# Fourth layer of a two-block model: the output written with tokens in rows, and the gated unit's norm weight and bias applied behind the mixing

## The chip, the cores and the metric

The kernel runs on one core of a Trainium2 chip. The metric is the device time of one execution in microseconds (us). The engines named below are PE (matrix products), DVE and POOL (elementwise work), ACT (functions of one input, copies) and SP (issues DMAs). PE's results land in eight banks of 128x512 numbers.

## The reference, cut to what matters

The program runs a first block and then four layers, each `x = x + rmsnorm(branch(h))`. The change lies in the fourth layer, the gated unit, and in what follows it, the end of the program:

```python
def sgu_branch(h, w_in, ln_g, ln_b, w_s, b_s, w_out):
    uv, z = jnp.split(h @ w_in, [2 * SGU_WIDTH], axis=-1)
    u, v = jnp.split(jax.nn.gelu(uv), 2, axis=-1)
    v = layernorm(v, ln_g, ln_b).reshape(bsz, L // SGU_CHUNK, SGU_CHUNK, SGU_GROUPS, SGU_GROUP_DIM)
    w = jnp.where(tril[None], w_s, 0.0)
    s = jnp.einsum('gts,bnsgc->bntgc', w, v) + b_s.T[:, :, None]
    return (u * s * jax.nn.silu(z)) @ w_out

    x = x + rmsnorm(y, post_norm[i])        # second_block, each layer
```

There are 512 tokens, 1024 channels, chunks of 128 tokens and 16 groups of 64 channels. Since `w` is applied along tokens and the norm's weight and bias belong to channels, the mixing of `g * n + b` equals `g * mix(n) + b * rowsum(w)`.

## The kernel before

Activations lie with channels in partitions: a tile is 128 channels by 512 tokens, and 1024 channels make KD = 8 tiles. An fp32 product is made of three faster ones: each operand is split into a high and a low part, and `Core.product` (lines 486 to 488) issues high by high, low by high and high by low, each over 512 columns. Weights come from memory as slabs of 16 blocks of 128x128 in a ring. ACT copies a slab into `ring_high` (line 443) and DVE takes the difference into `ring_low` (line 448). `split_high` and `split_low` place that work: when the tile that ends a slab is full in its bank, the slab two further on is split. In the stage below this falls to every second tile.

Each engine has one queue and works it in the order in which the stages were written. The stages that matter here are these.

- `stage_tokmajor` makes v with tokens in partitions (TC = 4 tiles of 128 tokens).
- `stage_sgu` makes the eight z tiles on PE. DVE meanwhile takes statistics of v, and then goes through a loop over the z tiles. For i below 4 it normalises one token tile of v and multiplies by the norm's weight and adds its bias, both repeated over all partitions in `L.LG` (lines 3698 to 3700). At i = 4 it masks `L.W` (line 3702). In every pass it does `split_low`, then empties the bank (`times_root`, line 1589), then multiplies the gate of the tile before into u (`factor`, line 3684). After its z tiles PE mixes (line 3738): for each of eight channel tiles 4 chunks by 2 groups of 64 channels, into banks 4 to 7, used twice. DVE adds the bias `L.BS` (line 3717), multiplies by u (line 3720), ACT makes the high part (line 3028) and DVE the low part (line 3032).
- `gated_output` multiplies by the output weights: four output tiles together in banks 3 to 6, over k as the low parts become ready, then four more one by one. ACT squares each output tile and copies it (lines 1307, 3109), DVE sums the squares (line 1330), and PE adds them over partitions with a matrix of ones (lines 1336 and 1345).
- `stage_finish` takes the root on ACT (line 1367), its reciprocal on DVE (line 1426), scales eight tiles (line 1430), adds them to x, alternately on DVE and POOL (line 1416), and SP stores each tile (line 3802).

## Time and profile before

| What | us |
|---|---|
| median of 3 runs | 2144.12 (2143.81 to 2145.57) |
| the profiled execution | 2148.43 |
| its span | 2146.3 |
| PE busy in the span | 1979.9 (92%) |
| DVE busy | 1337.9 (62%) |
| ACT busy | 862.5 (40%) |
| POOL busy | 466.7 (22%) |

PE is the engine that is busy nearly always, so the places to look at are those where it is not. A table of busy times by stretch finds them, the timeline of the engines in such a stretch tells in which order things happen there, and the groups by line tell what one instruction takes. In a timeline row the first number is the start and the second the duration, both in us. A record of PE lasts longer than the distance to the next, since products overlap in the pipeline; what one costs is the distance between starts. A full fp32 product of 512 columns leaves two records, a fast one leaves one.

### The profile page before, as it was taken

Reading aid. Unit: us, or ns where it says so; the run is one execution under the profiler, and the core shown is the slowest. Engines: PE = TensorE matmul, PEld = TensorE weight load, DVE = VectorE, ACT = ScalarE, POOL = GpSimd, SP = SyncE. Lnnn points to the kernel's source line nnn. Section 1 sums busy time; section 2 is a strip of 40 time slices with the busy share of each in tenths; the row PEclk is TensorE's granted clock in tenths of the full one; section 3 lists DMA queues with packets and bytes.
Section 4 is the critical chain, followed back from the end, with each engine's and each line's share of the span. In section 5 each row is a group of like instructions: output and inputs, shape, how many; then the busy total and the mean of one; then the engine's idle time right before and its main releaser. Section 6 shows DMA issues by size and latency. Waiting matters only on the chain.

```text
span 2146.3 us, 24904 instructions
## 1 busy us (share of the span) xinstructions
PE 1979.9 (92%) x9910; PEld 1556.6 (73%) x9910; DVE 1337.9 (62%) x1935; ACT 862.5 (40%) x1248; POOL 466.7 (22%) x393
## 2 busy tenths in 40 slices
PE   7798898999999999999999899988999999899986
PEld 5686776778567888768887676866777766578865
DVE  7997985636549236555557454677378477737474
ACT  5324566312278224422232343355352354434332
POOL 0574110535059403033300101011002010100001
PEclk9999999999999999999999999999999999999998
DMA  3234431234222434433556526211122210123211
GB/s 145 84 140 156 131 126 49 87 139 162 89 98 98 157 118 157 157 108 129 175 153 153 137 80 125 79 59 41 59 103 80 97 40 20 40 79 129 97 60 59
DMA packets 63890, 225.20 MB, mean 105 GB/s; under 512 B 14288, under 2 KB 31360, under 8 KB 43424
## 3 DMA queue, kind: packets, MB, share of 16 engines
q1 hardware_dynamic: 22896, 162.54, 21.9%
q0 software_dynamic: 19760, 45.83, 7.2%
q10 hardware_dynamic: 21120, 15.26, 3.2%
q8 instruction: 78, 1.28, 0.2%
q14 instruction: 36, 0.29, 0.0%
HBM read 208.72 MB, written 14.81 MB: 104 GB/s over the span
## 4 chain that ended last, share of the span: by engine, by line
PE 63%; DVE 11%; ACT 5%; issue 3%; ACTq 1%; DMA 1%; POOL 0%; DVEq 0%; POOLq 0%
PE bank L486 18%; PE bank L487 18%; PE bank L488 18%; PE bank L485 2%; DVE ring_low L448 2%; ACT ring_high L443 2%; PE bank L3421 1%; PE bank L3452 1%; ACTq L2596 1%; ACT swa_s L3313 1%; PE bank L621 1%; DVE lru_x L2028 1%; PE bank L2114 1%; DVE swa_s L3231 1%; PE bank L3437 1%
## 5 line engine op out<-in xcount | busy, mean ns | idle before, releaser
L486 PE MATMUL bank<-h_high,ring_high 128*128 128x512 f32 x1248 | 505.5, 405 | 47.0 <-DVE ring_low L448 13.9
L448 DVE TENSOR_TENSOR ring_low<-ring,ring_high 128x2048 fp32r<-128x2048 f32 x135 | 328.3, 2432 | 316.9 <-ACT ring_high L443 316.5
L487 PE MATMUL bank<-h_low,ring_high 128*128 128x512 f32 x1248 | 491.7, 394 | 0.0
L488 PE MATMUL bank<-h_high,ring_low 128*128 128x512 f32 x1248 | 491.3, 394 | 0.0
L443 ACT ACTIVATE ring_high<-ring 128x2048 fp32r<-128x2048 f32 x144 | 275.3, 1912 | 431.4 <-PE bank L488 424.5
L486 PEld LDWEIGHTS bank<-h_high,ring_high 128*128 128x128 f32 x1248 | 238.2, 191 | 113.9 <-issue 52.4
L487 PEld LDWEIGHTS bank<-h_low,ring_high 128*128 128x128 f32 x1248 | 238.4, 191 | 52.7 <-issue 4.6
L488 PEld LDWEIGHTS bank<-h_high,ring_low 128*128 128x128 f32 x1248 | 237.7, 190 | 51.0
L448 POOL TENSOR_TENSOR ring_low<-ring,ring_high 128x2048 fp32r<-128x2048 f32 x9 | 44.4, 4929 | 375.1 <-ACT ring_high L443 375.1
L486 PE MATMUL bank<-gated_high,ring_high 128*128 128x512 f32 x256 | 104.1, 407 | 8.3 <-DVE sq L3717 5.0
L487 PE MATMUL bank<-gated_low,ring_high 128*128 128x512 f32 x256 | 102.2, 399 | 0.0
L488 PE MATMUL bank<-gated_high,ring_low 128*128 128x512 f32 x256 | 101.8, 398 | 0.0
L486 PEld LDWEIGHTS bank<-gated_high,ring_high 128*128 128x128 f32 x256 | 49.1, 192 | 22.3 <-issue 7.5
L486 PE MATMUL bank<-ring_high,h_high 128*128 128x512 f32 (+1 forms) x160 | 60.5, 378 | 3.5 <-ACT u_tok L2730 2.1
L1307 ACT ACTIVATE sq<-bank 128x512 f32<-128x512 f32 x32 | 19.3, 603 | 104.5 <-PE bank L488 104.5
L487 PE MATMUL bank<-ring_low,h_high 128*128 128x512 f32 (+1 forms) x160 | 59.6, 373 | 0.0
L488 PE MATMUL bank<-ring_high,h_low 128*128 128x512 f32 (+1 forms) x160 | 59.6, 372 | 0.0
L3563 ACT ACTIVATE mla_s<-mla_s,mla_st 128x128 f32<-128x128 f32 (+1 forms) x64 | 36.0, 563 | 58.3 <-DVE mla_st L3475 56.1
L487 PEld LDWEIGHTS bank<-gated_low,ring_high 128*128 128x128 f32 x256 | 48.9, 191 | 11.8 <-issue 1.0
L488 PEld LDWEIGHTS bank<-gated_high,ring_low 128*128 128x128 f32 x256 | 48.9, 191 | 11.4
L485 PE MATMUL bank<-lru_x,ring 128*128 128x512 f32 x112 | 50.0, 609 | 3.6 <-DVE lru_x L1903 3.6
L486 PE MATMUL bank<-xs_high,ring_high 128*128 128x512 f32 x128 | 50.9, 397 | 1.1 <-DVE ring_low L448 1.1
(528 smaller groups left out, 3857.7 us busy)
## 6 DMA issues: line engine op xcount, KB each, us to landing
ring<-slabs SPq DMA_DIRECT2D x149, 1024.0 KB, 4.8
acs_rows<-acs_rows POOLq DMA_DIRECT2D x16, 512.0 KB, 4.6
s_outputs<-s_ca POOLq DMA_DIRECT2D x4, 1152.0 KB, 5.6
x<-xT SPq DMA_DIRECT2D x2, 2048.0 KB, 8.3
exp_acs<-acs_rows POOLq DMA_DIRECT2D x16, 256.0 KB, 8.8
s_b<-s_br POOLq DMA_DIRECT2D x8, 512.0 KB, 4.4
s_rows<-s_powers POOLq DMA_DIRECT2D x16, 256.0 KB, 6.6
s_inputs<-s_w POOLq DMA_DIRECT2D x8, 512.0 KB, 3.0
```

The lines of the kernel that those rows point to most:

```text
L443: act.activation(self.ring_high[:, self.splits_before[s] % AHEAD, :], self.ring[:, s % RING, :], ACT.Copy)\
L448: dve.tensor_tensor(self.ring_low[:, s % RING, :], self.ring[:, s % RING, :], self.ring_high[:, self.splits_before[s] % AHEAD, :].bitcast( ...
L485: return pe.matmul(out, w, x, start=start, stop=stop)
L486: pe.matmul(out, w[0], x[0], start=start, stop=False)
L487: pe.matmul(out, w[0], x[1], start=False, stop=False)
L488: return pe.matmul(out, w[1], x[0], start=False, stop=stop)
L621: pe.matmul(C.bank[u.b][:, 0:n], C.ones[:], C.sq[:, i % 4, 0:n], start=(k == 0), stop=(k == len(grp) - 1)).then_inc(summed.sem, 1)
L2028: dve.tensor_tensor_scan(L.XL[:, m, :], L.R[:, m, :], q, 0.0, ALU.mult, ALU.add)\
L2114: mm = pe.matmul(C.bank[u.b][:], L.V[:, mt, a:a + P], L.PT[:, mt, :], start=(mt == 0), stop=(mt == 1))
L2596: act.dma_start(self.L.TZ[b % 2][16 * m:16 * m + 16, :, :], rows[:, :, 16 * m:16 * m + P])\
L3231: ins = dve.scalar_tensor_tensor(out=L.S[:, j % 2, n, e, lo:256], in0=C.bank[u.b][:, n % 2 * 256 + lo:n % 2 * 256 + 256], scalar=C.st[:, 1 ...
L3563: ins = act.activation(s, s, ACT.Exp, bias=st[:, 0, i:i + 1], accum_out=st[:, 1, i:i + 1])
```

## The change

The output is made with tokens in partitions. The slabs of the output weights are laid out in two halves of 512 channels. `stage_finish` now holds the output products: the parts of the gated tiles are the stationary operand and 512 columns of the slab the moving one, four token tiles together for the first half, and then for the second half in the order of the table `order`, so that token tiles end one after the other. ACT squares each bank and sums it along the row in the same instruction, DVE multiplies the bank by the norm's weight (repeated over partitions in `L.G`), and when both halves of a token tile are there the root, the reciprocal and two instructions `out * root + x` follow. x with tokens in rows is needed for that: PE transposes it in two times 16 blocks (`x_rows`) and ACT copies them out (`keep_rows`).

In `stage_sgu` DVE only normalises v. The norm's weight comes in when the mixing is read from its bank (`scalar_tensor_tensor` with `ln_g`). The bias times the row sums of `L.W` is added into `L.BS` before: PE makes the row sums after z tile 4 with four products of ones by `L.W`, into banks 4 and 5, and DVE reads them after z tile 5, in eight instructions. The mask of `L.W` moves from the fifth pass of DVE's loop to the third. The first 16 transposes stand behind z tile 5 on PE, the others behind z tile 7; all use banks 4 to 7.

```diff
--- before.py
+++ after.py
@@ -170,9 +170,8 @@
                 add("sgu_v", [("d_w_in", span(k * P), span(DM + half * 512 + j * P))])
     for m in range(KD):
         add("sgu_z", tile("d_w_in", KD, span(2 * DM + m * P)))
-    add("sgu_out", [("d_w_out", span(k * P), span(m * P)) for k in range(KD) for m in range(4)])
-    for m in range(4, KD):
-        add("sgu_out", tile("d_w_out", KD, span(m * P)))
+    for half in range(2):
+        add("sgu_out", [("d_w_out", span(k * P), span(half * 512 + j * P)) for k in range(KD) for j in range(4)])
 
 
 def weight_stream():
...
@@ -3652,11 +3651,28 @@
     C.pinned = (4, 5, 6, 7)
     tiles = [C.take_tile(KD) for _ in range(KD)]
     C.pinned = ()
+    row_sums = [C.take_given(4 + n) for n in range(2)]
+    L.x_uses = [C.take_given(4 + t) for _ in range(2) for t in range(TC)]
     banks = [C.take_given(4 + j % 4) for j in range(KD)]
     vn = C.reserve("vn", TC)
     sq = C.reserve("lnsq", 2)
     wm = C.reserve("wm", 1)
     gate = L.gate
+
+    def keep_rows(act, h):
+        for t, u in enumerate(L.x_uses[TC * h:TC * h + TC]):
+            C.full(act, u)
+            act.activation(L.XT[:, t, 512 * h:512 * h + 512], C.bank[u.b][:], ACT.Copy).then_inc(C.bank_read[u.b], 1)
+
+    def x_rows(pe, h):
+
+        pe.wait_ge(C.x_settled.sem, C.x_settled.at(KD - 1))
+        for t, u in enumerate(L.x_uses[TC * h:TC * h + TC]):
+            C.open(pe, u)
+            for k in range(4):
+                mm = pe.transpose(C.bank[u.b][:, k * P:(k + 1) * P], C.X[:, 4 * h + k, t * P:(t + 1) * P], C.ident[:])
+            mm.then_inc(C.bank_full[u.b], 1)
+
     with C.stage() as block:
         @block.sync
         def _(sp):
@@ -3668,8 +3684,13 @@
             act.activation(L.MV[:, :, 1:2], L.MV[:, :, 1:2], ACT.Sqrt, bias=C.eps[:]).then_inc(sq.sem, 1)
             for i, (u, _) in enumerate(tiles):
                 C.split_high(act, u)
+                if i == KD - 1:
+                    keep_rows(act, 1)
                 C.read(act, u)
                 act.activation(L.Z[:, i, :], L.Z[:, i, :], ACT.Silu).then_inc(gate.curve.sem, 1)
+                if i == 5:
+                    act.wait_ge(vn.sem, vn.at(TC - 1))
+                    keep_rows(act, 0)
             for j in range(KD):
                 gate.high_on_act(act, j)
 
@@ -3695,10 +3716,8 @@
                 if i < TC:
 
                     v = L.V[:, i, :]
-                    ln(dve.tensor_scalar(v, v, L.MV[:, i, 0:1], L.MV[:, i, 1:2], ALU.subtract, ALU.mult))
-                    ln(dve.tensor_tensor(v, v, L.LG[:, 0, :], ALU.mult))
-                    dve.tensor_tensor(v, v, L.LG[:, 1, :], ALU.add).then_inc(vn.sem, 1)
-                if i == TC:
+                    dve.tensor_scalar(v, v, L.MV[:, i, 0:1], L.MV[:, i, 1:2], ALU.subtract, ALU.mult).then_inc(vn.sem, 1)
+                if i == 2:
                     dve.tensor_tensor(L.W[:], L.W[:], C.mask[:].unsqueeze(1).to_broadcast([P, 16, P]), ALU.mult)\
                         .then_inc(wm.sem, 1)
                 C.split_low(dve, u)
@@ -3706,7 +3725,16 @@
                 times_root(dve, i, C.bank[u.b]).then_inc(C.bank_read[u.b], 1)
                 if i > 0:
                     factor(i - 1)
+                if i == 5:
+                    for n, w in enumerate(row_sums):
+                        C.full(dve, w)
+                        for j in range(4 * n, 4 * n + 4):
+                            ins = dve.scalar_tensor_tensor(out=L.BS[:, j, :], in0=C.bank[w.b][:, (j % 4) * P:(j % 4) * P + P],
+                                                           scalar=C.col("ln_b", j), in1=L.BS[:, j, :], op0=ALU.mult, op1=ALU.add)
+                            if j % 4 == 3:
+                                ins.then_inc(C.bank_read[w.b], 1)
             factor(KD - 1)
+            C.read(dve, row_sums[1])
             for j, u in enumerate(banks):
                 C.full(dve, u)
                 v = lambda ap: ap.rearrange("p (n t) -> p n t", n=TC)
@@ -3714,7 +3742,8 @@
                 s = C.sq[:, j % 4, :]
                 if j >= 4:
                     dve.wait_ge(gate.mul.sem, gate.mul.at(j - 4))
-                dve.tensor_tensor(v(s), v(C.bank[u.b][:]), b, ALU.add).then_inc(C.bank_read[u.b], 1)
+                dve.scalar_tensor_tensor(out=v(s), in0=v(C.bank[u.b][:]), scalar=C.col("ln_g", j), in1=b, op0=ALU.mult, op1=ALU.add)\
+                    .then_inc(C.bank_read[u.b], 1)
                 C.read(dve, u)
                 dve.wait_ge(gate.factor.sem, gate.factor.at(j))
                 dve.tensor_tensor(L.U[:, j, :], L.U[:, j, :], s, ALU.mult).then_inc(gate.mul.sem, 1)
@@ -3725,9 +3754,18 @@
         @block.tensor
         def _(pe):
             seen = set()
-            for t in tiles:
+            for i, t in enumerate(tiles):
                 C.gemm(pe, t, C.H.tiles(KD), seen)
-            pe.wait_ge(wm.sem, wm.at(0))
+                if i == 4:
+                    pe.wait_ge(wm.sem, wm.at(0))
+                    for n, w in enumerate(row_sums):
+                        C.open(pe, w)
+                        for e in range(2):
+                            mm = pe.matmul(C.bank[w.b][64 * e:64 * e + 64, :], C.ones[:, 0:64], L.W[:, 8 * n + e:8 * n + 8:2, :],
+                                           start=True, stop=True)
+                        mm.then_inc(C.bank_full[w.b], 1)
+                if i in (5, KD - 1):
+                    x_rows(pe, 0 if i == 5 else 1)
             for j, u in enumerate(banks):
                 C.open(pe, u)
                 for n in range(TC):
@@ -3748,9 +3786,12 @@
     L.Z = C.at("sgu_z", [P, KD, T], A + 32 * KB)
     L.W = C.at("sgu_w", [P, 16, P], A + 48 * KB)
     L.BS = C.at("sgu_bs", [P, KD, P], A + 56 * KB)
-    L.LG = C.at("sgu_ln", [P, 2, DM], A + 60 * KB)
     L.BN = C.at("sgu_bn", [P, TC, 2, 6], A + 68 * KB)
     L.MV = C.at("sgu_mv", [P, TC, 2], A + 69 * KB)
+    L.O = C.at("out", [P, TC, DM], A + 32 * KB)
+    L.SQ = C.at("out_sq", [P, 2 * TC, 512], A + 16 * KB)
+    L.XT = C.at("x_rows", [P, TC, DM], A + 60 * KB)
+    L.G = C.at("out_g", [P, DM], A + 76 * KB)
     hk = C.H.tiles(KD)
     entry = L.entry = Entry(C, last, 3)
     L.gelu = C.reserve("sgu_gelu", KD)
...
@@ -3778,29 +3819,105 @@
     return last
 
 
-def stage_finish(C, last):
-
-    st = C.reserve("stored", 16 * KD)
-    last.last_steps()
+def stage_finish(C, L):
+
+
+
+    st = C.reserve("stored", 16 * 2 * TC)
+    squared, rooted, scaled, ended, based = [C.reserve(f"end_{x}", n) for x, n in
+                                             (("squared", 2 * TC), ("root", TC), ("scaled", 2 * TC), ("tile", 2 * TC), ("base", 1))]
+    sums, base, root = lambda h, t: C.st[:, 2, TC * h + t:TC * h + t + 1], C.st[:, 3, 0:TC], C.st[:, 3, TC:2 * TC]
+    gate = L.gate
+    first = [C.take_bank() for _ in range(TC)]
+    rows, ends = [], []
+    for k in range(KD):
+        use = first[-1]
+        if k < KD - 1 and C.block_no % SLAB + 4 >= SLAB:
+            C.midway += 1
+            use = SlabSpent(C.midway)
+            ends.append((k, use))
+        rows.append(C.take_blocks(4, use))
+    second = [C.take_bank() for _ in range(TC)]
+    more = [C.take_blocks(4, second[-1]) for _ in range(KD)]
+    order = [(0, 0), (1, 0), (0, 4), (1, 4), (2, 0), (2, 4), (3, 0), (3, 4)]
+    cols = lambda h: slice(512 * h, 512 * h + 512)
     with C.stage() as block:
+        @block.sync
+        def _(sp):
+            C.load_slabs(sp, block.slabs)
+            for t in range(TC):
+                for h in range(2):
+                    sp.wait_ge(ended.sem, ended.at(2 * t + h))
+                    sp.dma_start(C.io["y"][:, t, cols(h)], L.O[:, t, cols(h)]).then_inc(st.sem, 16)
+            sp.wait_ge(st.sem, st.base + 16 * 2 * TC)
+
+        @block.tensor
+        def _(pe):
+            seen = set()
+
+            def product(u, t, k, row):
+                s, i = row[0]
+                C.wait_slab(pe, s, seen)
+                mm = C.product(pe, C.bank[u.b][:], tuple(x[:, t * P:(t + 1) * P] for x in gate.parts.tile(k)), C.block(s, i, 4),
+                               k == 0, k == KD - 1)
+                if k == KD - 1:
+                    mm.then_inc(C.bank_full[u.b], 1)
+                return mm
+
+            for u in first:
+                C.open(pe, u)
+            for k in range(KD):
+                pe.wait_ge(gate.low.sem, gate.low.at(k))
+                for t, u in enumerate(first):
+                    mm = product(u, t, k, rows[k])
+                if k in dict(ends):
+                    mm.then_inc(C.slab_spent, 1)
+            for t, k0 in order:
+                if k0 == 0:
+                    C.open(pe, second[t])
+                for k in range(k0, k0 + 4):
+                    product(second[t], t, k, more[k])
+
         @block.scalar
         def _(act):
-            last.on_act(act)
+            def square(h, t, u):
+                C.full(act, u)
+                act.activation(L.SQ[:, TC * h + t, :], C.bank[u.b][:], ACT.Square, accum_out=sums(h, t)).then_inc(squared.sem, 1)
+
+            act.activation(C.eps8[:, 5:6], C.eps[:], ACT.Sqrt)
+            for _, use in ends:
+                C.split_high(act, use)
+            C.split_high(act, first[-1])
+            for t, u in enumerate(first):
+                square(0, t, u)
+            for t, u in enumerate(second):
+                square(1, t, u)
+                act.wait_ge(based.sem, based.at(0))
+                act.wait_ge(squared.sem, squared.at(TC + t))
+                act.activation(root[:, t:t + 1], sums(1, t), ACT.Sqrt, bias=base[:, t:t + 1], scale=1.0 / DM).then_inc(rooted.sem, 1)
 
         @block.vector
         def _(dve):
-            last.on_dve(dve)
-
-        @block.gpsimd
-        def _(pool):
-            last.on_pool(pool)
-
-        @block.sync
-        def _(sp):
-            for k in range(KD):
-                last.done(sp, k)
-                sp.dma_start(C.io["yT"][:, k, :], C.X[:, k, :]).then_inc(st.sem, 16)
-            sp.wait_ge(st.sem, st.base + 16 * KD)
+            def scale(h, t, u):
+                C.full(dve, u)
+                dve.wait_ge(squared.sem, squared.at(TC * h + t))
+                dve.tensor_tensor(L.O[:, t, cols(h)], C.bank[u.b][:], L.G[:, cols(h)], ALU.mult).then_inc(scaled.sem, 1)
+
+            for _, use in ends:
+                C.split_low(dve, use)
+            C.split_low(dve, first[-1])
+            for t, u in enumerate(first):
+                scale(0, t, u)
+            dve.tensor_scalar(base, C.st[:, 2, 0:TC], 1.0 / DM, EPS, ALU.mult, ALU.add).then_inc(based.sem, 1)
+            for t, u in enumerate(second):
+                scale(1, t, u)
+                dve.wait_ge(rooted.sem, rooted.at(t))
+                C.vchain.link(dve, dve.reciprocal(root[:, t:t + 1], root[:, t:t + 1]))
+                for h in range(2):
+                    C.read(dve, L.x_uses[TC * h + t])
+                    dve.wait_ge(scaled.sem, scaled.at(TC * h + t))
+                    dve.scalar_tensor_tensor(out=L.O[:, t, cols(h)], in0=L.O[:, t, cols(h)], scalar=root[:, t:t + 1],
+                                             in1=L.XT[:, t, cols(h)], op0=ALU.mult, op1=ALU.add).then_inc(ended.sem, 1)
 
 
 def build(nc, io, upto=99):
...
```

On DVE, in the loop of `stage_sgu`, from z tile 5 to z tile 6: `sgu_z<-bank` empties a z tile, `sgu_u<-sgu_u,sgu_z` is `factor`, `sgu_bs<-bank` reads the row sums. Before:

```order
L448 TENSOR_TENSOR ring_low_53<-ring_52,ring_high_54 128x2048
L1589 TENSOR_TENSOR sgu_z_194<-bank,norm_root_72 128x512
L3684 TENSOR_TENSOR sgu_u_192<-sgu_u_192,sgu_z_194 128x512
L1589 TENSOR_TENSOR sgu_z_194<-bank,norm_root_72 128x512
L3684 TENSOR_TENSOR sgu_u_192<-sgu_u_192,sgu_z_194 128x512
```

And in the change:

```order
L447 TENSOR_TENSOR ring_low_53<-ring_52,ring_high_54 128x2048
L1588 TENSOR_TENSOR sgu_z_194<-bank,norm_root_72 128x512
L3705 TENSOR_TENSOR sgu_u_192<-sgu_u_192,sgu_z_194 128x512
L3732 SCALAR_TENSOR_TENSOR sgu_bs_196<-bank,cols_58,sgu_bs_196 128x128 x8
L1588 TENSOR_TENSOR sgu_z_194<-bank,norm_root_72 128x512
L3705 TENSOR_TENSOR sgu_u_192<-sgu_u_192,sgu_z_194 128x512
```

The eight reads of the row sums stand behind the split of a slab, the emptying of z tile 5 and a factor.

On PE, at the seam of z tile 5 and z tile 6 in the change (before, the last row of tile 5 is followed by the first of tile 6); `ident` and `x` mark the transposes:

```order
L485 MATMUL bank<-h_high_50,ring_high_54 128x512
L486 MATMUL bank<-h_low_51,ring_high_54 128x512
L487 MATMUL bank<-h_high_50,ring_low_53 128x512
L3673 MATMUL bank<-ident_60,x_49 128x128 x16
L485 MATMUL bank<-h_high_50,ring_high_54 128x512
```

Sixteen transposes now stand between the two tiles; the first four write bank 4 and the next four bank 5, which hold the row sums.

On DVE, the end of the program. Before, behind the sums of squares:

```order
L1426 RECIPROCAL root_57<-root_57 128x512
L1430 SCALAR_TENSOR_TENSOR sgu_z_194<-sgu_z_194,cols_58,root_57 128x512 x2
L1416 TENSOR_TENSOR x_49<-x_49,sgu_z_194 128x512
L1430 SCALAR_TENSOR_TENSOR sgu_z_194<-sgu_z_194,cols_58,root_57 128x512 x2
L1416 TENSOR_TENSOR x_49<-x_49,sgu_z_194 128x512
```

In the change, the last two token tiles:

```order
L3904 TENSOR_TENSOR out_199<-bank,out_g_202 128x512
L3915 RECIPROCAL st_63<-st_63 128x1
L3919 SCALAR_TENSOR_TENSOR out_199<-out_199,st_63,x_rows_201 128x512 x2
L3904 TENSOR_TENSOR out_199<-bank,out_g_202 128x512
L3915 RECIPROCAL st_63<-st_63 128x1
L3919 SCALAR_TENSOR_TENSOR out_199<-out_199,st_63,x_rows_201 128x512 x2
```

The reciprocal of 512 columns is replaced by one of one column for each token tile, and only the last tile's four instructions stand behind the last product.

## Rows read from the trace of the kernel before

**Rows 1.** Busy time by stretch: us, then PE, PEld, DVE, ACT, POOL, clock, DMA.

```profile
2017.20:2060.70 43.50, 43.50 (x193) 35.28 (x193) 38.25 (x43) 14.81 (x15) 0.00 (x0) 1.00 0.28 97
2060.70:2078.80 18.10, 9.39 (x128) 7.92 (x128) 15.81 (x23) 6.32 (x8) 0.00 (x0) 0.83 0.15 59
```

**Rows 2.** Timeline behind the last product, all engines: start, us, engine, line, operation.

```profile
2125.43 0.39 PE L488 MATMUL bank<-gated_high,ring_low 128*128 128x512 f32 x1
2125.85 0.60 ACT L1307 ACTIVATE sq<-bank 128x512 f32<-128x512 f32 x1 [5.26 <-PE bank L488]
...
2126.50 1.13 PE L1345 MATMUL bank<-sq,ones 128*128 128x512 f32 x2 [0.69 <-ACT sq L1307]
2127.67 0.69 ACT L1367 ACTIVATE root<-bank,eps 128x512 f32<-128x512 f32 x1 [0.73 <-PE bank L1345]
2128.39 3.35 DVE L1426 RECIPROCAL root<-root 128x512 f32<-128x512 f32 x1 [7.56 <-ACT root L1367]
2131.77 1.41 DVE L1430 SCALAR_TENSOR_TENSOR sgu_z<-sgu_z,cols,root 128x512 f32<-128x512 f32 x2
...
2142.13 1.58 POOL L1416 TENSOR_TENSOR x<-x,sgu_z 128x512 f32<-128x512 f32 x1 [1.35 <-DVE sgu_z L1430]
```

**Rows 3.** Timeline of PE at the gathered sum of squares.

```profile
2122.74 1.02 PE L1336 MATMUL bank<-root,ones 128*128 128x512 f32 x2
...
2123.83 0.39 PE L487 MATMUL bank<-gated_low,ring_high 128*128 128x512 f32 x1
```

**Rows 4.** Groups by line and shape: busy us, mean ns of one, idle before.

```profile
L3563 ACT ACTIVATE mla_s<-mla_s,mla_st 128x512 f32<-128x512 f32 x16 | 11.6, 723 | 1.2
L3563 ACT ACTIVATION_READ_ACCUMULATOR mla_s<-mla_s,mla_st 128x1 f32 x64 | 11.9, 186 | 0.0
L2140 DVE RECIPROCAL st<-st 128x1 f32<-128x1 f32 x16 | 2.5, 157 | 1.4 <-ACT probs L2158 1.2
L1502 DVE SCALAR_TENSOR_TENSOR x<-mla_out,cols,x 128x512 f32<-128x512 f32 x8 | 6.0, 746 | 0.0
L3231 DVE SCALAR_TENSOR_TENSOR swa_s<-bank,st,swa_bias 128x128 f32<-128x128 f32 x16 | 5.5, 345 | 1.3 <-DVE swa_y L3264 1.1 <-DVE swa_s L3271 0.2
L485 PE MATMUL bank<-lru_x,ring 128*128 128x512 f32 x112 | 50.0, 609 | 3.6 <-DVE lru_x L1903 3.6
```

**Rows 5.** Timeline from the last product of z tile 7.

```profile
2060.28 0.39 PE L488 MATMUL bank<-h_high,ring_low 128*128 128x512 f32 x1
2060.60 3.71 PE L3738 MATMUL bank<-sgu_w,sgu_v 128*64 128x128 f32 x64
...
2060.71 1.91 ACT L443 ACTIVATE ring_high<-ring 128x2048 fp32r<-128x2048 f32 x1
...
2062.65 2.29 DVE L448 TENSOR_TENSOR ring_low<-ring,ring_high 128x2048 fp32r<-128x2048 f32 x1 [2.06 <-ACT ring_high L443]
2064.86 0.68 DVE L1589 TENSOR_TENSOR sgu_z<-bank,norm_root 128x512 f32<-128x512 f32 x1
...
2066.85 0.68 DVE L3717 TENSOR_TENSOR sq<-bank,sgu_bs 128x512 f32<-128x512 f32 x1
```

**Rows 6.** Timeline of PE in the third layer, ten transposes in a row.

```profile
1732.38 1.31 PE L3437 MATMUL bank<-ident,mla_s 128*128 128x128 f32 x10
```

**Rows 7.** Busy time by stretch: a pause of PE and what follows; behind two other pauses.

```profile
1557.40:1561.50 4.10, 0.07 (x2) 0.06 (x1) 3.08 (x5) 1.41 (x2) 0.00 (x0) 0.90 0.54 226
1561.50:1567.50 6.00, 6.00 (x14) 4.72 (x15) 5.22 (x9) 3.86 (x4) 0.00 (x0) 0.50 0.00 1
...
1926.00:1929.30 3.30, 3.27 (x8) 2.62 (x9) 3.05 (x5) 1.34 (x2) 0.00 (x0) 0.50 0.02 5
...
2078.90:2083.00 4.10, 4.10 (x10) 3.23 (x11) 3.52 (x6) 2.42 (x3) 0.00 (x0) 0.51 0.00 0
```

**Rows 8.** Timeline where the output products start, DVE and PE.

```profile
2077.82 0.69 DVE L3717 TENSOR_TENSOR sq<-bank,sgu_bs 128x512 f32<-128x512 f32 x1
...
2078.87 0.77 PE L486 MATMUL bank<-gated_high,ring_high 128*128 128x512 f32 x1 [5.00 <-DVE sq L3717]
```

14 lines of the change are left out of this document (7 added, 7 removed).

## The prediction

> **What bounds the kernel now.** I read the busy time by stretch first: PE is without a gap while it makes the z tiles (43.5 of 43.5 us), and from the end of z tile 7 at 2060.7 to the first output product it is busy 9.4 of 18.1 us [rows 1]. Then I read the timeline behind the last product: that product ends at 2125.43 + 0.39 = 2125.8, and the span at 2146.3, so 20.5 us pass in which PE makes one more product and a chain of single instructions on ACT, DVE, POOL and SP runs [rows 2]. The reader should see two kinds of time. Up to z tile 7, whatever is put on PE lengthens the program, since PE never waits there. Behind the last product, whatever is taken from the chain shortens it. The stretch of 18.1 us between them hangs on z tile 7 alone: ACT starts to split a slab 0.04 us after that tile is done, DVE follows, then z tile 7 is emptied, and the first read of a mixed bank comes at 2066.85, 6.2 us behind the tile [rows 5]. The output products start 0.4 us after the read of the bank of channel tile 6 has ended [rows 8].
>
> **The end of the program.** It loses the square, the sum by ones, the root, the reciprocal of 3.35 us and twelve scalings and additions on DVE with POOL's four [rows 2]. What stands behind the last product now is: a square with its sum (0.60 as the square takes now [rows 2], and 0.19 for reading the accumulator [rows 4]), the scaling by the weight (0.69, an elementwise read of a bank [rows 8]), a reciprocal of one column (0.16 [rows 4]), two instructions with a column and two tensors (0.75 each [rows 4]), and the handing over between engines, some 0.1 in all, since consecutive DVE instructions overlap a little. That is 0.8 + 0.7 + 0.2 + 1.5 + 0.1 = 3.3 us; the root of one column lies beside the scaling. The store is of the same size as before: POOL's last addition ends at 2143.7 and the span at 2146.3, 2.6 us later [rows 2]. So 5.9 us in place of 20.5: **-14.6 us**. The gathered sum, which PE makes in the midst of the last output tile, goes too: from its start at 2122.74 to the second product behind it at 2123.83 are 1.09 us, of which one product of 0.23 would stand there anyway: **-0.9 us** [rows 3]. The output products stay 192 in number and 512 columns wide; I take their rate as unchanged. The slabs of the second half are split while 24 products of the first two groups run (24 x 0.23 = 5.5 us, against 1.9 + 2.3 on ACT and DVE [rows 5]), so I cost that at nothing; without the cover it would be 4.2 us.
>
> **Row sums on PE.** Four fp32 products of 512 columns. A full one costs two records, and 112 records took 50.0 us [rows 4], so 0.89 us. These have 64 columns of weights and go in turn to the two halves of the partitions, as the mixing does: there 64 records, 32 products of 128 columns, take 3.7 us [rows 5], 0.12 each, about half of 0.89 x 128 / 512 = 0.22. So the four cost 1.8 us in pairs, 3.6 if they go singly; I take pairs, since the mixing has the same form. The change of form at the seam shows where mixing follows the z tiles: 0.32 us from the last start to the next in place of 0.23 [rows 5]. That is 0.1, and there are two seams: **+2.0 us**. The Trainium skill (TensorEngine Tiling (Array Packing), section Key Properties) says that a change of tiling mode, other than a change of tile, drains the engine. It speaks against four such products in the midst of a dense stream; it names no price, and by the row the two drains are the 0.2 us counted here.
>
> **The first transposes and the wait that they bring.** Ten transposes take 1.31 us with a last one of some 0.28, so 0.11 each [rows 6], and 16 take 1.8 us. But the first four write bank 4, and bank 4 holds row sums until DVE has read it. DVE comes to that read behind the split of a slab which may start only when z tile 5 is done, as the order of DVE shows. This is the pattern that rows 5 show behind z tile 7: from the tile's end to the second instruction behind the emptying are 2064.86 + 0.60 - 2060.67 = 4.8 us, then a factor of 0.6, 5.4 us in all. Four reads of the row sums follow. One of 128 columns with a column operand and a bank takes 0.345 us [rows 4], and as overlap takes some 0.08 off, four take 1.1 us. So PE stands still for 6.6 us. What is queued behind it there are z tiles 6 and 7, and with them everything to the end; no other wait absorbs it, since DVE and ACT are idle and waiting for PE. The second bank is read 1.05 us later, and the 12 transposes behind that take 1.3. From the end of z tile 5 to the start of z tile 6: 6.6 + 1.05 + 1.3 = **+9.0 us**. The second 16 transposes stand behind z tile 7, where PE has 6.2 us until DVE reads the first mixed bank; 1.8 for transposes, ACT's copies behind its split, and then the mixing of one channel tile fit in that: nothing. Without that cover they would cost 1.8.
>
> **The clock.** Behind a pause of 4.1 us PE ran at half of its 2.4 GHz for 6.0 us, behind another for 3.3, and where the output products start for 4.1 [rows 7]. The new pause of 6.6 us will do the same. Of a half-clock stretch of 3.3 to 6.0 us the first 1.05 lies in the wait for the second bank; half of the rest is lost, 1.1 to 2.5 us. I take **+1.6**; the lower end is 0, should the clock stay up. The half clock at the start of the output products exists before, too; I leave it as it is, within 1 us either way.
>
> **DVE's other edits.** Eight multiplications and additions of v's tiles leave DVE, the mask moves forward: nothing, since PE runs through that stretch without a gap [rows 1], so DVE is covered there. The read of a mixed bank takes 0.75 with a column operand [rows 4] in place of 0.69 [rows 8], and seven of them stand ahead of the output's start: **+0.4 us**. One fewer table of 1 MB and one more of 0.5 MB are loaded on POOL's queue in the stage before: nothing.
>
> **Sum.** -14.6 - 0.9 + 2.0 + 9.0 + 1.6 + 0.4 = -2.5 us. The profiled execution took 2148.4 us (2.1 outside its span), so it would take 2145.9. The median of the runs is 4.3 lower, and the same difference makes 2144.1 - 2.5 = 2141.6.
>
> **Rivals.**
> A, the pause costs less: the clock stays up behind it (-1.6), and the output products start with 3.3 us of half clock in place of 4.1 (-0.4) [rows 7]. Then -4.5, 2139.6 us. For it: where the half clock begins varies from pause to pause. Against it: the pauses in the rows all brought it.
> B, the row sums go singly (+1.8): -0.7, 2143.4. Against it stands the mixing's rate.
> C, the pause is hidden, because PE would have stood still later anyway: then only the transposes' 1.8 stay of the 9.0, and no half clock, so -2.5 - 7.2 - 1.6 = -11.3, 2132.8. For it speaks only the large stretch of 18.1 us; against it, that this stretch is tied to z tile 7 by ACT's start 0.04 us behind it [rows 5].
> D, slower: the half clock lasts from the pause through z tiles 6 and 7. Each of their 48 products would cost 0.2 more, +9.6, and with 0.5 of that counted already the sum is +6.6: 2150.7. It beats the gain from some 15 products at half clock beyond those counted, and is slower by over 0.2% from some 36. Against it: the stretches at half clock in rows 7 end within 6.0 us of dense work. The Trainium skill (TensorE: Matmul & The Clock Gate, section Seeing it yourself) reports a clock that stayed throttled for over 50 us; no row here shows that.
> That the change doesn't do what it says would mean a tail that stays long. The order of DVE excludes that for the code; a store that took longer by 2 us would still leave -0.5.
>
> **How the numbers follow.** Forecast 0.53, A 0.20, B 0.13, C 0.08, D 0.06. The forecast's own range is 2139.9 to 2143.2, from the unknown clock. The range for 8 in 10 reaches from below A, which has the same spread, to above B: 2137.8 to 2145.0; C and D are left out. Some 0.2% (4.3 us) is what a measurement of this kernel can tell from no change. A and C are faster by more than that, and a little of the forecast: 0.29. D is slower: 0.06. Within: 0.65.
>
> **What would show it.** In the changed kernel's timeline of PE, some 6 to 7 us without a product ahead of the first transposes, released by DVE's reads of the row sums; if it is missing, the forecast's largest cost is wrong. The four row sums should take about 2 us, the stretch from z tile 7 to the output's start 18 to 19 us, and the time from the last product to the end about 6 us. If PE waits between the first and the second half of the output products, the cover of the slabs' split was too thin. If the tail is over 8 us, the two last stores are what I mis-sized.

## The result, and the profile after

| Kernel | median, us | lowest to highest, us | ratio to before | 95% interval |
|---|---|---|---|---|
| before (5 runs beside after) | 2145.57 | 2143.81 to 2148.51 | | |
| after (5 runs) | 2135.06 | 2131.86 to 2138.98 | 0.9946 | 0.9930 to 0.9963 |

The change made the kernel faster by 0.54%, which is 11.6 us by the ratio, with an interval of 8 to 15 us (the medians lie 10.5 us apart). The forecast was 2141.6 us with a range of 2137.8 to 2145.0, and most of its chance lay on a difference too small to measure. It was wrong: the gain is more than four times the 2.5 us forecast, and 2135.06 lies below the range.

The profiled execution of after took 2132.46 us with a span of 2130.7; the one of before had 2146.3. So 15.6 us have gone between these two executions, and the first question is where. A mark that both kernels share is the product of `root` by ones on TensorE (PE in the rows; VectorE is DVE there, and ScalarE ACT) near the end of the stage before the changed ones. In the timeline of before (start and duration in us, engine, line, operation) it stands here:

```profile
1954.92 1.02 PE L1551 MATMUL bank<-root,ones 128*128 128x512 f32 x2
```

and in the timeline of after here:

```profile
1942.00 1.02 PE L1550 MATMUL bank<-root,ones 128*128 128x512 f32 x2
```

From this mark to the end are 2146.3 - 1954.9 = 191.4 us before and 2130.7 - 1942.0 = 188.7 after: 2.7 less. **The changed stages gave about what the forecast said of them, 2.5 us. The other 12.9 us between these two executions had gone before the changed stages began**, in code whose instructions the diff does not touch.

First the changed part. The end of the program in after, all engines, answers to [rows 2]:

```profile
2124.70 0.39 PE L487 MATMUL bank<-ring_high,gated_low 128*128 128x512 f32 x1
2125.13 0.60 ACT L3885 ACTIVATE out_sq<-bank 128x512 f32<-128x512 f32 x1 [4.37 <-PE bank L487]
2125.62 0.19 ACT L3885 ACTIVATION_READ_ACCUMULATOR out_sq<-bank 128x1 f32 x1
...
2125.92 0.69 DVE L3904 TENSOR_TENSOR out<-bank,out_g 128x512 f32<-128x512 f32 x1 [3.23 <-ACT out_sq L3885]
2126.53 0.15 DVE L3915 RECIPROCAL st<-st 128x1 f32<-128x1 f32 x1
2126.71 1.41 DVE L3919 SCALAR_TENSOR_TENSOR out<-out,st,x_rows 128x512 f32<-128x512 f32 x2
```

The last product ends at 2124.70 + 0.39 = 2125.1, the span at 2130.7: 5.6 us, where before had 20.5. The row sums on TensorE:

```profile
2030.66 0.39 PE L487 MATMUL bank<-h_high,ring_low 128*128 128x512 f32 x1
2030.98 1.94 PE L3764 MATMUL bank<-sgu_w,ones 128*64 128x512 f32 x8
2032.85 0.50 PE L485 MATMUL bank<-h_high,ring_high 128*128 128x512 f32 x1
```

From the last start ahead of them to the first behind them are 2.19 us, of which one product of 0.23 stands there anyway: 1.96 us. The wait ahead of the first transposes, all engines, from the last product of z tile 5 to the first of z tile 6, and then the busy time of that stretch (us, then PE, PEld, DVE, ACT, POOL, granted clock, DMA):

```profile
2038.24 0.39 PE L487 MATMUL bank<-h_high,ring_low 128*128 128x512 f32 x1
...
2038.66 1.91 ACT L442 ACTIVATE ring_high<-ring 128x2048 fp32r<-128x2048 f32 x1 [4.44 <-PE bank L487]
2040.60 2.29 DVE L447 TENSOR_TENSOR ring_low<-ring,ring_high 128x2048 fp32r<-128x2048 f32 x1 [6.45 <-ACT ring_high L442]
2042.81 0.69 DVE L1588 TENSOR_TENSOR sgu_z<-bank,norm_root 128x512 f32<-128x512 f32 x1
2043.41 0.68 DVE L3705 TENSOR_TENSOR sgu_u<-sgu_u,sgu_z 128x512 f32<-128x512 f32 x1
...
2044.01 2.15 DVE L3732 SCALAR_TENSOR_TENSOR sgu_bs<-bank,cols,sgu_bs 128x128 f32<-128x128 f32 x8
2045.28 3.77 PE L3673 MATMUL bank<-ident,x 128*128 128x128 f32 x16 [6.66 <-DVE sgu_bs L3732]
...
2048.70 0.78 PE L485 MATMUL bank<-h_high,ring_high 128*128 128x512 f32 x1
```

```profile
2038.60:2045.20 6.60, 0.03 (x1) 0.00 (x0) 4.60 (x8) 2.54 (x2) 0.00 (x0) 0.83 0.41 159
2045.20:2048.70 3.50, 3.42 (x17) 3.19 (x17) 0.97 (x4) 1.66 (x3) 0.00 (x0) 0.50 0.00 0
```

TensorE stands still for 6.66 us, as forecast, and the transposes behind it run at half clock. What has no counterpart in [rows 1 to 8] is the pace of products that the diff leaves alone. The products of the second block's recurrence are a clean example: 96 steps of three products each, without a gap (the columns are the shortest, median and longest duration in ns, and the first and last start in us). Before:

```profile
L486 PE MATMUL bank<-lru_high,ring_high x96: 394/394/395, 725.8 to 792.3; 128*128 128x512 f32 x96
```

After:

```profile
L485 PE MATMUL bank<-lru_high,ring_high x96: 389/389/389, 723.1 to 787.7; 128*128 128x512 f32 x96
```

95 steps of three products took 66.5 us before, 0.2333 a product, and 64.6 after, 0.2267. The same holds for the other products that read a tile of the arena, the space behind the fixed tables in which the stages keep their own tiles. Start to start, from the traces' records (only neighbours on the same tile, 0.2 to 0.3 us apart):

| moving operand | intervals | before, us | after, us | sum of the differences, us |
|---|---|---|---|---|
| h (not in the arena) | 3535 | 0.2273 | 0.2273 | 0.0 |
| gated | 731 | 0.2312 | 0.2270 | -3.1 |
| xs | 379 | 0.2335 | 0.2268 | -2.5 |
| q_latent | 285 | 0.2344 | 0.2267 | -2.2 |
| lru | 287 | 0.2333 | 0.2267 | -1.9 |
| merged | 191 | 0.2344 | 0.2267 | -1.5 |
| mem_y | 184 | 0.2333 | 0.2267 | -1.2 |

Together with some smaller ones that is 13 us, of which 0.4 lies behind the mark, in the output products. What moved them is a line of the diff to which the forecast gave no term:

```diff
-        ("q_norm", 6), ("kv_norm", 2), ("sinks", 16)]
+        ("q_norm", 6), ("kv_norm", 2), ("sinks", 16), ("ln_g", 8), ("ln_b", 8)]
```

Sixteen columns of four bytes make the fixed table `cols` 64 bytes longer in each partition, and the arena, which begins behind the tables at the next multiple of 64, moved from byte 147008 to byte 147072. h (from byte 32896) and the ring of weights (from byte 65664) lie ahead of that table and stayed. Counted from a multiple of 256, h and the ring are at 128, and the arena went from 64 to 128.

That the paces and the mark give nearly the same figure, 13 and 12.9 us, is in part chance. Five versions below have the arena where after has it and the same 9120 products ahead of the mark, and they reach it at 1942.6 (asum4), 1943.8 (best), 1945.0 (early), 1946.3 (b64) and 1951.5 us (aln). What the place is worth in time has to be read from medians.

### The profile page after: what moved, and what is told of

It reads as the page before. It is cut to its first block, busy times and chain, and to the rows that moved or that the text cites. A ratio compares the mean times of both kernels' runs of the same rounds, so it can differ in the third digit from the quotient of the medians.

```text
span 2130.7 us, 24989 instructions
## 1 busy us (share of the span) xinstructions
PE 1972.1 (93%) x9946; PEld 1560.0 (73%) x9946; DVE 1316.7 (62%) x1936; ACT 863.9 (41%) x1259; POOL 452.8 (21%) x389
## 4 chain that ended last, share of the span: by engine, by line
PE 63%; DVE 11%; ACT 6%; issue 3%; ACTq 1%; DMA 0%; DVEq 0%
PE bank L485 18%; PE bank L487 18%; PE bank L486 18%; PE bank L484 2%; DVE ring_low L447 2%; ACT ring_high L442 2%; PE bank L3451 1%; PE bank L3420 1%; ACT swa_s L3312 1%; ACTq L2595 1%; DVE swa_s L3230 1%; DVE lru_x L2027 1%; PE bank L2113 1%; PE bank L620 1%; PE bank L3436 1%
## 5 line engine op out<-in xcount | busy, mean ns | idle before, releaser
L485 PE MATMUL bank<-h_high,ring_high 128*128 128x512 f32 x1248 | 505.8, 405 | 47.7 <-DVE ring_low L447 12.9
L485 PE MATMUL bank<-gated_high,ring_high 128*128 128x512 f32 x192 | 77.7, 405 | 3.4 <-DVE gated_low L3031 3.0
L486 PE MATMUL bank<-gated_low,ring_high 128*128 128x512 f32 x192 | 75.8, 395 | 0.0
L487 PE MATMUL bank<-gated_high,ring_low 128*128 128x512 f32 x192 | 75.7, 394 | 0.0
L1306 ACT ACTIVATE sq<-bank 128x512 f32<-128x512 f32 x24 | 14.3, 598 | 89.3 <-PE bank L487 89.3
L3420 PE MATMUL bank<-mla_k,mla_q 128*128 128x128 f32 (+3 forms) x128 | 41.3, 469 | 9.3 <-ACT mla_k L3552 7.6
L486 PE MATMUL bank<-xs_low,ring_high 128*128 128x512 f32 x128 | 49.8, 389 | 0.0
L487 PE MATMUL bank<-xs_high,ring_low 128*128 128x512 f32 x128 | 49.8, 389 | 0.0
```

Of the source, the lines that this page charges most:

```text
L485: pe.matmul(out, w[0], x[0], start=start, stop=False)
L486: pe.matmul(out, w[0], x[1], start=False, stop=False)
L487: return pe.matmul(out, w[1], x[0], start=False, stop=stop)
L3420: mm = pe.matmul(C.bank[u.b][:, 0:(i + 1) * P], L.Q[:, h, i * P:(i + 1) * P], L.K[:, h % 4, 0:(i + 1) * P], start=True, stop=True)
```

## The experiments

**The move alone.** `b64` is the kernel before with the arena 64 bytes higher, `b128` with 128, and `a64` is the kernel after with 64 more, so that its arena has the address of b128's.

```diff
-    C.arena = (C.off + 63) // 64 * 64
+    C.arena = (C.off + 63) // 64 * 64 + 64
```

> The kernel before, with nothing changed but that everything in the arena lies 64 bytes per partition higher, as the 16 new columns of the table put it in the changed kernel. Address theory (products whose moving operand starts at 64 past a multiple of 128 bytes run .229 to .235 us each instead of .2267, and that is the 12.9 us which the changed kernel had gained before its changed stage began): 12 to 13 us below before, ratio near .994, products reading xs, lru, q_latent and gated at .2267 us, those reading h as before at .2273. Rival (the gain comes from the loads, from the code, or from one run to the next): no difference to before.

Measured: 2139.59 us, ratio 0.9963 (0.9950 to 0.9976), 7.9 us below before, interval 5 to 11. The pace is the one of after; b64's row of the recurrence:

```profile
L486 PE MATMUL bank<-lru_high,ring_high x96: 389/389/389, 724.0 to 788.6; 128*128 128x512 f32 x96
```

A version that differs from before in nothing but the arena's addresses is faster by two thirds of what the change gained. For that part the rival is falsified. The gain also falls short of the expected 12 to 13 us.

> The kernel before with the arena 128 bytes per partition higher, so that its place within 128 bytes is that of before. Address theory (only the place within 128 bytes counts): no difference to before, products reading xs, lru and gated at .233 us. Rival (any move of the arena does it, for example away from a neighbour): 12 to 13 us below before.

Measured: 2145.04 us, ratio 0.9993 (0.9984 to 1.0002): no difference, as expected. But its pace is not that of before; b128's row has 65.2 us for 95 steps, 0.229 a product:

```profile
L486 PE MATMUL bank<-lru_high,ring_high x96: 394/394/397, 722.5 to 787.7; 128*128 128x512 f32 x96
```

So the place within 128 bytes does not tell it all.

> The changed kernel with the arena 64 bytes per partition higher, so that its place within 128 bytes is again that of the kernel before. This leaves the edits that the forecast costed, without the move. Address theory: 12 to 13 us above the changed kernel, and 2 to 3 us below before (ratio near .9988), as the sum of the forecast had it. Rival (the gain of the changed kernel hangs on something else): as the changed kernel, ratio near .9946.

Measured: 2140.51 us, ratio 0.9975 (0.9965 to 0.9985), 5.4 us below before. It is between the two theories, nearer to the address theory: half of the gain of after is gone. What the edits alone are worth comes out of two pairs with like addresses: a64 against b128 is 0.9975 / 0.9993 = 0.9982, and after against b64 is 0.9946 / 0.9963 = 0.9983, 3.7 us both times, though the intervals of the ratios leave some 3 and 4.5 us to either side. The stretch from the mark to the end is steadier: a64 has 189.2 us (mark at 1945.8, span 2135.0) and b128 191.8 (1950.8, 2142.6); after has 188.7 and b64 191.1 (1946.3, 2137.4). That is 2.6 and 2.4 us for the edits. **Without the move the change gains 2 to 4 us**, near the forecast's sum.

**Which address counts.** `bring` is the kernel before with the ring 64 bytes higher and the arena at 0 from a multiple of 256 (what lies between the two goes up by 128); h stays at 128. `b192` moves only the arena, by 192 bytes, to 0. `ball` moves everything by 64 bytes and the arena by 128, so that h, ring and arena are all at 192.

```diff
     ring_at = C.off          # bring: "C.off += 64" ahead of this line and behind the ring
-        self.off = 16512
+        self.off = 16576
-    C.arena = (C.off + 63) // 64 * 64
+    C.arena = (C.off + 63) // 64 * 64 + 64
```

(The first line stands for bring's edit; the others are ball's.)

> The kernel before with the arena at a multiple of 128 bytes, as in the run that moved it by 64, and the ring of weight slabs, which gives the stationary operands, put 64 bytes off its multiple of 128. Theory that only the moving operand's place counts: as the run that moved the arena alone, 6 to 8 us below before, all products at .2267 to .2273 us. Rival (the place of the weights counts as well): the 3500 products that read h slow down from .2273 to .230 or more, by 10 us or more together, and the gain is gone.

Measured: 2153.21 us, ratio 1.0037 (1.0023 to 1.0051), 8 us above before. The products that read h slow down though h has not moved. In the stretch of 43.5 us ahead of the end of z tile 7, where before made 193 products [rows 1], bring makes 189:

```profile
2027.90:2071.40 43.50, 43.50 (x189) 34.61 (x187) 38.26 (x43) 13.99 (x14) 0.00 (x0) 1.00 0.26 95
```

Over 3534 intervals h's pace is 0.2334 where before had 0.2273, 21 us in all; with the tiles of the arena, which are faster than in before, the differences add up to +15. The place of the weights counts.

> The kernel before with the arena 192 bytes higher: a multiple of 128 bytes again, but another place within 256 than after the move by 64. Theory that the place within 128 bytes decides: xs, lru, q_latent and gated at .2267 us, 6 to 8 us below before, as with 64. Rival (the place within 256 bytes decides, since the move by 128 gave .229 for xs where before had .2335): a pace between, and less than 4 us.

Measured: 2150.59 us, ratio 1.0022 (1.0013 to 1.0031), 4.7 us above before. Both expectations missed: xs is at 0.2324 us and lru at 0.2333, as slow as before, so a multiple of 128 is not good in itself; and the differences of pace over all tiles add up to -1 to -3 us, which gives no loss. Part of the loss may be the clock: the mean granted clock of b192's 12 runs is 0.9683, of the 18 runs of before beside it 0.9708, and 0.0025 of 2150 us is 5.4 us of work at most. Why the clock was lower there is not settled.

> The kernel before with everything in the on-chip memory 64 bytes per partition higher and the arena 128 bytes higher, so that the normalised input h, the ring of weights and the arena all stand at the same place within 256 bytes (192), where before h and the ring stood at 128 and the arena at 64. Theory that the place of the moving operand against the place of the weights decides (equal places give .2267 us, an arena 64 below the ring .2335, 64 above it .229, 128 away .232): h stays at .2273, xs, lru, q_latent and gated come to .2267, 6 to 9 us below before, as with the arena moved by 64 alone. Rival (the place itself decides, and 128 within 256 is the good one, which the run with the ring moved and the two with the arena moved further don't exclude): h and all others slow down to .229 or .2335, 6 us or more above before.

Measured: 2137.32 us, ratio 0.9963 (0.9952 to 0.9975), the same as b64, with the same paces: h 0.2273, lru 0.2267 (ball's row):

```profile
L486 PE MATMUL bank<-lru_high,ring_high x96: 389/389/389, 722.4 to 787.0; 128*128 128x512 f32 x96
```

In ball nothing stands at the address that it had in b64, but moving operand and weights again stand at the same distance from a multiple of 256. So it is not the address of the one or of the other that sets the pace but **how the moving operand's place stands to that of the weights**. lru and h in the profiled executions:

| moving operand's place less the ring's, bytes | pace, us | seen in |
|---|---|---|
| 0 | 0.2267 to 0.2273 | h in all but bring; lru in after, b64, ball |
| +64 | 0.2289 | lru in b128, a64, bring |
| -64 | 0.2333 | lru in before; h in bring |
| +128 | 0.2333 | lru in b192 |

The table holds within 0.001 us for tiles whose high and low part both lie in the arena (lru, xs, mem_y). Of q_latent, merged, gelu and, in the last two layers, gated one part lies in the fixed buffer `merged`, and they follow it less closely: q_latent has 0.2344 in before, 0.2267 in b64, 0.2333 in b128, 0.2289 in b192 and bring. Whether the pattern repeats with 256 bytes or with more was not tried, and why the place counts is not shown by these runs. b128 and before, both at 64 from a multiple of 128, have different paces, so it is not 128.

The differences of pace add up to 13 us in b64 and ball, the time fell by 8 (5 to 11); in bring they add up to +15, and the time rose by 8. Where the rest stays is open. A part may go through the clock, whose mean is 0.9690 and 0.9695 in the runs of b64 and ball against 0.9704 and 0.9705, worth 2 to 3 us at most. But after, asum4, aln, best and early, which have the same fast pace, have means of 0.9707 to 0.9748, so a faster stream does not lower the clock in every version. A part may go into waits: ahead of the mark TensorE stands still for 129 us in bring, where before has 138. For b64 and ball this settles nothing, they have 134 and 139.

**The wait ahead of the first transposes.** `asum4` is after with VectorE's reading of the row sums one z tile earlier.

```diff
-                if i == 5:
+                if i == 4:
                     for n, w in enumerate(row_sums):
                         C.full(dve, w)
```

> The changed kernel with one number changed: VectorE reads the row sums behind z tile 4 instead of z tile 5, so that its 8 operations of 2.15 us no longer stand between the end of z tile 5 and the first transposes. Theory that TensorE's 6.6 us pause there lies on the path: the pause shrinks by about the 2.15 us of those reads, and if VectorE's other work for tile 5 then ends it, by no more; if the pause falls short enough that the clock is not halved behind it, 1.6 us go as well: 2 to 9 us below the changed kernel. Rival (the pause is given back later): as the changed kernel.

Measured: 2127.26 us, ratio 0.9916 (0.9902 to 0.9929), 7.8 us below after by the medians. From the mark (1942.6) to the end (2121.6) are 179.0 us, 9.7 less than in after. The timeline of asum4, all engines:

```profile
1942.60 0.59 PE L1550 MATMUL bank<-root,ones 128*128 128x512 f32 x1
...
2034.68 2.15 DVE L3732 SCALAR_TENSOR_TENSOR sgu_bs<-bank,cols,sgu_bs 128x128 f32<-128x128 f32 x8
...
2038.84 0.39 PE L487 MATMUL bank<-h_high,ring_low 128*128 128x512 f32 x1
2039.07 1.91 PE L3673 MATMUL bank<-ident,x 128*128 128x128 f32 x16
...
2040.73 0.48 PE L485 MATMUL bank<-h_high,ring_high 128*128 128x512 f32 x1
```

The pause is not 2.15 us shorter but gone. The reads now run while TensorE makes z tile 5, so banks 4 and 5 are free when the transposes come. The expectation's lower bound took the reads for what the pause consists of. It consists of the whole chain that stands ahead of them on VectorE: the split of a slab, the emptying of the bank, the factor. The clock stays up in z tile 6 too:

```profile
2041.00:2048.00 7.00, 7.00 (x32) 5.78 (x32) 4.79 (x5) 3.40 (x7) 0.00 (x0) 1.00 0.32 136
```

**The gated unit's half undone.** `aln` is after with the norm's weight and bias applied to v as before, and without the row sums. The mask of `L.W` goes back to the fifth pass of the loop, and the weight and bias are loaded as a table again; these lines are left out here.

```diff
-                    dve.tensor_scalar(v, v, L.MV[:, i, 0:1], L.MV[:, i, 1:2], ALU.subtract, ALU.mult).then_inc(vn.sem, 1)
+                    ln(dve.tensor_scalar(v, v, L.MV[:, i, 0:1], L.MV[:, i, 1:2], ALU.subtract, ALU.mult))
+                    ln(dve.tensor_tensor(v, v, L.LG[:, 0, :], ALU.mult))
+                    dve.tensor_tensor(v, v, L.LG[:, 1, :], ALU.add).then_inc(vn.sem, 1)
```

> The changed kernel with the gated unit's half of the change undone: the norm's weight and bias are again applied to v by two more VectorE operations per tile in the first half of the stage, and the row sums, their 8 reads and the per-channel operand are gone; the output with tokens in rows, its transposes and the longer table stay. Theory that the gated unit's half only cost time here (2.0 us of row sums on TensorE, 0.4 us of VectorE's operand, and the pause of 6.6 us with 1.6 us of halved clock behind it, which the earlier reading of the row sums took away): 9 to 11 us below the changed kernel, 1 to 3 us below the version that reads the row sums behind tile 4. Rival (VectorE, with 2.4 us more per tile for the norm, holds TensorE up in the first four tiles): no more than 6 us below the changed kernel.

Measured: 2126.11 us, ratio 0.9907 (0.9891 to 0.9924), 9.0 us below after and 1.2 below asum4 by the medians (the intervals of these two overlap). From the mark (1951.45) to the end (2129.3) are 177.9 us, 10.8 less than in after and 1.2 less than in asum4. This is as expected: in this program the gated unit's half of the change only costs time, nearly all of it through the pause, and what the edits gain comes from the output's half alone.

**The second transposes.** `best` is aln with the second 16 transposes behind the mixing products instead of ahead of them. ScalarE's copies move with them, which is left out here.

```diff
-                if i in (5, KD - 1):
-                    x_rows(pe, 0 if i == 5 else 1)
+                if i == 5:
+                    x_rows(pe, 0)
...
                 mm.then_inc(C.bank_full[u.b], 1)
+            x_rows(pe, 1)
```

> The version with the output in rows, the longer table and the norm applied to v as before, and with the second half's transposes and the copies out of them put behind the mixing products, into TensorE's wait for the gated product, where 4.6 us stand idle. Theory that the transposes there are covered: 1.6 us less than the same version with them ahead of the mixing, some 21 us below before. Rival (the copies or the banks delay the first output products): no gain over that version, or up to 2 us more.

Measured: 2129.38 us, ratio 0.9926 (0.9909 to 0.9943), 3.3 us above aln by the medians; the intervals overlap. From the mark (1943.81) to the end (2125.8) are 182.0 us, 4.1 more than in aln. The rival holds, with more than its 2 us. TensorE in best:

```profile
2071.01 1.11 PE L3673 MATMUL bank<-ident,x 128*128 128x128 f32 x4 [0.81 <-DVE sq L3737]
2074.20 0.77 PE L485 MATMUL bank<-ring_high,gated_high 128*128 128x512 f32 x1 [2.07 <-ACT x_rows L3665]
```

The transposes take the banks over from the mixing one by one, the copies out of them come last on ScalarE, and the output's first product waits for these copies. The cover was there for TensorE's time but not for the banks.

**The wait at the output's start.** The waits of best, aln, after and before [rows 8] are all for a bank. `early` is aln with one line more, which puts the first four output sums into banks 0 to 3.

```diff
+    C.next_bank = 0
     first = [C.take_bank() for _ in range(TC)]
```

> The version with the output in rows, the longer table and the norm applied to v as before, with one line more: the first four output sums are put into banks 0 to 3, which the gate's tiles have left, instead of 3 to 6, which the mixing products still hold. There the first output product of that version waits until VectorE has read bank 6 at 2077.0, though its first operand is ready at 2068.4. Theory that this wait is the 18.6 us gap's last part and nothing else is late behind it: the first output product starts 8.6 us earlier, and with the halved clock behind the shorter gap partly gone the end comes 8 to 12 us earlier, near 2116 us, 28 us below before. Rival (the gated tiles or the output's weight slabs, whose splitting waits on the same VectorE, hold the products up instead): less than 4 us.

Measured: 2113.92 us, ratio 0.9851 (0.9835 to 0.9866), 32 us below before, 12 below aln, and faster than every other version. The mark and the start of the output in aln, and then the stretch behind it:

```profile
1951.45 1.02 PE L1550 MATMUL bank<-root,ones 128*128 128x512 f32 x2
...
2070.96 1.09 PE L3760 MATMUL bank<-sgu_w,sgu_v 128*64 128x128 f32 x16 [0.84 <-DVE sq L3737]
2077.05 0.76 PE L485 MATMUL bank<-ring_high,gated_high 128*128 128x512 f32 x1 [5.00 <-DVE sq L3737]
```

```profile
2077.00:2083.00 6.00, 5.95 (x14) 4.72 (x15) 3.61 (x6) 2.75 (x4) 0.00 (x0) 0.50 0.01 3
```

and the same in early:

```profile
1945.04 1.02 PE L1550 MATMUL bank<-root,ones 128*128 128x512 f32 x2
...
2064.48 1.09 PE L3760 MATMUL bank<-sgu_w,sgu_v 128*64 128x128 f32 x16 [0.83 <-DVE sq L3737]
2065.50 0.50 PE L485 MATMUL bank<-ring_high,gated_high 128*128 128x512 f32 x1
```

```profile
2065.50:2072.40 6.90, 6.90 (x32) 5.74 (x31) 6.76 (x12) 2.21 (x4) 0.00 (x0) 1.00 0.01 2
```

The output follows the last mixing product at once, at full clock. From the last start of z tile 7 (2058.46 in aln, 2051.98 in early) to the first output product are 18.6 us in aln and 13.5 in early: 5.1 less, not the 8.6 expected, since the last mixing products, which wait for banks themselves, stand ahead on TensorE. The output's stretch, from the first to the last of the 192 products, is 46.3 us in aln (to 2123.30) and 43.4 in early (to 2108.93). From the mark to the end 8.0 us go. The traces don't show the other 4 of the 12 between the medians, but the intervals of the two ratios leave some 5 us either way.

## Why the prediction was wrong, point by point

- **The step that failed** is that the sum has no term for the program outside the last two stages. The prediction says of the output products "I take their rate as unchanged", and of the tables only that one fewer of 1 MB and one more of 0.5 MB are loaded. It does not price the 16 columns of `cols`. By b64 their 64 bytes are worth 8 us, two thirds of the measured 11.6, since they bring the arena to the ring's distance from a multiple of 256; ball reaches the same pace and gain at other addresses. The traces of before held a warning: products that read h go at 0.2273 us, those that read a tile of the arena, the output products among them, at 0.229 to 0.234. The prediction costs a product at 0.23 and does not ask for the difference.
- **The end of the program**, forecast at -14.6 with 5.9 us left: 5.6 us left, -14.9. Right.
- **The gathered sum**, forecast at -0.9: the 192 output products take 45.7 us in after, and 46.6 with the gathered sum among them in before [rows 2, rows 8]. Of the 0.9 us some 0.4 is pace (0.2270 against 0.2293 us a product), and the half clock at their start differs too, so this term is not confirmed by itself.
- **Row sums**, forecast at +2.0 with the products in pairs: 1.96. Right; rival B, that they go singly, is out.
- **The wait ahead of the transposes**, forecast 6.6 us of pause and 9.0 in all: 6.66 of pause, and 10.1 us from the end of z tile 5 (2038.63) to z tile 6 (2048.70), where forecast and half clock together were 10.6. Right in mechanism and size, and asum4 shows that it lies on the path: with the pause gone the end came 9.7 us earlier in the trace and 7.8 by the medians. The time came out near rival C (2132.8), but C's mechanism, a hidden pause, did not occur.
- **The clock**, forecast at +1.6: the transposes and the start of z tile 6 run at 0.50, up to 2049.7 in the trace. Its size is not separated from the transposes'. Rival D, a clock that stays low through z tiles 6 and 7, did not occur.
- **VectorE's column operand**, forecast at +0.4: the read of a mixed bank takes 0.74 to 0.75 us in place of 0.69, and from z tile 7 to the output's start it is 19.05 us from start to start against 18.59, +0.46. Right in size; whether the transposes ahead of the mixing have a part in it is not separated.
- **The cover** of the second half's slabs: the 192 output products ran from 2079.02 to 2124.70, 45.7 us, and the trace shows no pause between the halves. Right.
- **The sum of these**, -2.5: 2.7 us less from the mark to the end in the traces of before and after, 2.4 and 2.6 between versions with like addresses, and 3.7 by the ratios of these. The stages were read rightly, and the answer was wrong because something outside them moved.
- The prediction also passed over a cost that is no part of the change. It saw that the output waits for the bank of channel tile 6 [rows 8] and left that as it is; early shows that the wait is for a bank that the rotation of banks had chosen, and that free banks are worth 8 us in the trace.

## What to carry to other kernels

A diff that makes a table longer moves everything behind it. Before pricing such a change, compare the start-to-start pace of like products by the tile they read; where it differs among tiles of one shape, the addresses matter, and a run of the old kernel with the buffers moved and nothing else changed tells what the move alone is worth. A pause ahead of an instruction that takes over a bank can be removed by freeing the bank one step earlier or by taking another one: here one number and one line were worth 8 and 12 us by the medians, more than the edits of the change without the move.

## What the runs showed of the hardware

In this program the pace of a stream of products over 512 columns with new weights each depends on where the moving operand starts within the partition relative to the weights: 0.2267 us with both at the same distance from a multiple of 256 bytes, 0.2289 with the moving one 64 bytes higher, 0.2333 with it 64 bytes lower or 128 higher. That is up to 3%, and for lru, xs and mem_y the profiled executions agree on it within 0.001 us. It holds whichever of the two is moved: bring slowed the products of h by moving the weights alone, and ball got the fast pace with all of them elsewhere. A faster stream did not give all of its time back: of 13 us of pace some 8 arrived (5 to 11). The cause of that is open.
